# A hybrid decoder step on one core: the mixer works on unnormalised rows, four x tiles accumulate side by side, banks are emptied in another order

## The chip, the cores and the metric

One core of one Trainium2 chip runs one inference step of a decoder layer. The metric is device time of the whole program in microseconds (us), median over runs. A text below calls VectorE DVE, ScalarE ACT, GpSimd POOL, SyncE SP and TensorE PE, as the profile does.

## The reference

288 tokens (256 of a prompt, 32 of 8 short sequences) of width 1024, all float32:

```
proj = rmsnorm(h, g) @ w_in                     # z 512 | xbc 1024 | dt 8 | u 512 | v 512
xbc  = silu(conv_b + sum_k conv_w[k] * xpad[:, k:k + l])      # 4 taps along the tokens
dt   = softplus(dt_raw + dt_bias);  y, state = ssd_chunked(xs, dt, -exp(a_log), B, C, state)
y    = _rms((y + d_skip * xs) * silu(z)) * ssd_norm_g
m    = rmsnorm(gelu(u) * chunk_mix(layernorm(gelu(v))), mlp_out_g)
h    = h + concat(y, m) @ w_out
h    = h + moe(rmsnorm(h))                      # 32 experts, top 4, 12 MB of weights each
h    = h + (p @ w_ple_proj) * sigmoid(rmsnorm(h) @ w_ple_gate)
```

`_rms(x)` is x times the inverse root of its row's mean square. The row's root is one number per token, so it can be multiplied in before or after a product over the width.

## The kernel before

The program is written by hand for five engines. Each has its own list of instructions and goes through it in order; semaphores tie them. PSUM has 8 banks; `plan_psum` lists every use of a bank (a job) in the order of TensorE's list with the number of reads that empty it, and deals the banks out in turn, or to a bank that is named. `open_bank` waits until all reads of the bank's previous job are done, `filled` waits until a bank is written, `stored` until it is emptied.

The mixer runs first, then 32 experts stream through, then the per-layer embedding and the final norm.

- Start: SP loads the rows h (L313 to L315), waits for the eight small parameter rows that ACT's queue loads into `prow` (`par_in`), and then issues w_dt, the x/B/C weights w_xbc in four quarters of 1 MB, w_spatial, and the z, u, v weights. DVE and ACT build the squares, DVE the root and the normalised rows xn; PE transposes `prow` (bank job par) and xn (jobs xT), and DVE's `turned` (L1461) multiplies by the norm's gain into aT.
- PE then projects dt (L648, L665) and the eight x tiles (`project_xbc`, L656: 8 matmuls of 128x288 each over the width). ACT's `store_xbc` (L1164, L1165) copies each tile out of its bank, DVE's `convolve` (L1473 and six L1477) takes the four taps, and ACT's Silu (L1202) closes it.
- Between the tiles lies the decay chain: DVE turns dt into a (L1487 to L1507), PE sums it (job acum, L673; acT, acb2, decs L691; the four acb, L699), DVE writes lmat from the acb banks (L1534, L1537), ACT takes exponentials (L1187 to L1198). The transposes of w_spatial (wT, L706) and of the bias (bT, L710) stand behind acb on PE, and x tiles 4 to 7 behind them.
- Then z of chunk 0 (L725), transposes for the convolution's outputs (L741), the products cb (L748), more transposes (xtm, btm, L756), the sequences' states h0T (L766) with z of chunk 1 and their products into the bank yos (L782), st (L794), the diagonal products yd (L804), yo1, the new states ns (L824), and zuv2 (L834), which is z, u and v of the 32 short rows; v and u follow.
- The experts: SP's `fetch_tile` (L358) keeps eight 2 MB buffers filled; from the first expert on, each fetch waits for PE to have used a tile.

POOL meanwhile builds constants, and when the experts' biases have landed splits them into three bf16 parts (L491 to L495).

Of the kernel before, what the change touches and what calls it, by code (L numbers as in the profile page):

```python
# [19 lines left out]
P = 128  # L20
# [22 lines left out]
def plan_psum():  # L43
# [5 lines left out]
    jobs = [("par", 2, None)]  # L49
# [5 lines left out]
    jobs += [(("xbc", t), 2, None) for t in range(4, 8)] + [("rep", 2, None), (("z", 0), 1, None)]  # L55
# [35 lines left out]
def build(nc, I, O):  # L91
    PS = plan_psum()
    ctx = ExitStack()
    with ctx:
# [54 lines left out]
        xn = view(6912, NCH, D)  # L149
# [87 lines left out]
        def up_cols(x, j, a, hf, n):  # L237
# [13 lines left out]
            "eac_ok end_moe fin_ss fss g_ok g_ready gex gf_in gl_ok h0_in h0t_used hf_out hfin hss ident_ok idle_ok "  # L251
# [3 lines left out]
            "gm_in xact_ok xdtd_ok xn_ok xt_full xt_ready y_full y_ok y_out ygs yn_ok yo_ok ysb_ok z_in")  # L255
# [55 lines left out]
        def _(sp):  # L311
# [121 lines left out]
        def _(pool):  # L433
            n_done = [0]

            def step(ins):
# [6 lines left out]
            pool.dma_start(pb[:, 0:HEADS], I["dt_bias"][0].partition_broadcast(P)).then_inc(S["pb_in"], 16)  # L443
            pool.dma_start(pb[:, HEADS:2 * HEADS], I["a_log"][0].partition_broadcast(P)).then_inc(S["pb_in"], 16)
            pool.dma_start(pb[:, 2 * HEADS:], I["d_skip"][0].partition_broadcast(P)).then_inc(S["pb_in"], 16)
# [38 lines left out]
                               pattern=[[L_S, B_S], [-1, T_S]], channel_multiplier=0).then_inc(S["consts"], 1)  # L484

# [43 lines left out]
            pool.tensor_tensor(wrt[:, :, :], wrt[:, :, :], over(pf[:, :, 7], [P, KD, NE]), ALU.mult).then_inc(S["wrt_ok"], 1)  # L529
# [44 lines left out]
        def _(pe):  # L574
# [17 lines left out]
            keep_clock(24, 7, idle_rows)  # L592
            pe.wait_ge(S["ident_ok"], 1)
            pe.wait_ge(S["par_in"], 16 * 8)
            o = open_bank("par")
            for k in range(KD):
                mm = pe.transpose(o[:, 33 * k:33 * k + 33], prow[0:33, k * P:(k + 1) * P], ident[0:33, 0:33])
            close_bank("par", mm)
# [29 lines left out]
            keep_clock(10, 7, idle_rows)  # L628
# [15 lines left out]

            o = cleared("dtT")
# [3 lines left out]
            close_bank("dtT", mm)  # L649

            def project_xbc(ts):
                for t in ts:
                    o = open_bank(("xbc", t))
                    for k in range(KD):
                        pe.wait_ge(xbc_in[k // 2], 16)
                        mm = pe.matmul(o[:, 0:T], w_xbc[:, k, t * P:(t + 1) * P], aT[:, k, :],  # L656
                                       start=(k == 0), stop=(k == KD - 1))
                    close_bank(("xbc", t), mm)

            project_xbc((0,))  # L660
# [6 lines left out]
            project_xbc((1, 2))  # L667
# [25 lines left out]
            project_xbc((3,))  # L693
# [8 lines left out]
            pe.wait_ge(S["wmask"], 1)  # L702
            for q in range(2):
                o = open_bank(("wT", q))
                for j in range(4):
                    mm = pe.transpose(o[:, j * P:(j + 1) * P], wsp[:, 4 * q + j, :], ident[:, :])  # L706
                close_bank(("wT", q), mm)
            pe.wait_ge(S["bs_in"], 16)
            o = open_bank("bT")
            close_bank("bT", pe.transpose(o[:, 0:MHEADS], bsn[0:MHEADS, :], ident[0:MHEADS, 0:MHEADS]))  # L710
            project_xbc(range(4, 8))
# [57 lines left out]
            h0_rows(0)  # L769
            h0_rows(1)  # L770
            for b in range(0, B_S, 2):
                if b + 2 < B_S:
                    h0_rows(b + 2)
                    h0_rows(b + 3)
# [347 lines left out]
        def _(act):  # L1122
# [55 lines left out]
            for t in (1, 2, 3):  # L1178
                store_xbc(t)
# [215 lines left out]
        def _(dve):  # L1395
# [149 lines left out]
            for t in range(4, 8):  # L1545
                convolve(t)
# [464 lines left out]
```

## Time and profile before

| | us |
|---|---|
| median of 3 runs | 1163.11 |
| lowest, highest | 1161.58, 1163.46 |
| the profiled execution's own time | 1164.74 |
| its span, first to last instruction | 1163.0 |
| PE busy in the span | 1096.3 |
| DVE, ACT, POOL busy in the span | 388.0, 142.8, 33.3 |

The profile is one execution. Its views are the chain of work that ended last, a timeline per engine, the waits by releaser, the busy time of stretches ("windows"), and the DMA issues with their time to landing. A busy time counts an engine as busy in which something ran at all, also where it ran at a low clock.

### The profile page before, as it was taken

To read this page: it belongs to the slowest core of one execution; us is meant where nothing else is said; L and a number is where in the kernel's file an instruction comes from. 1 tells how busy PE (TensorE), PEld (TensorE's weight loads), DVE (VectorE), ACT (ScalarE), POOL (GpSimd) and SP (SyncE) were. 2 spreads that over 40 slices of the span, in tenths; PEclk is the share of its full clock that TensorE was granted. 3 is DMA by queue.
4 is the path that set the end of the run, shared out by engine and by line. 5 is a ranking of instruction groups with operands and counts; after the bars stand their busy time and mean duration, and the time that the engine had idled before them with its cause. 6 is when DMAs were issued, how large, how long until landed. Compare 5 with 4: busy or idle time off the path is not lost.

```text
span 1163.0 us, 16351 instructions
## 1 busy us (share of the span) xinstructions
PE 1096.3 (94%) x6471; PEld 446.0 (38%) x6475; DVE 388.0 (33%) x988; ACT 142.8 (12%) x320; POOL 33.3 (3%) x81
## 2 busy tenths in 40 slices
PE   8699999999999999989898899999999898989896
PEld 4465445334343333333333233334333333333332
DVE  3756657233223131313131123222313131313155
ACT  2232113101010001000000100001000000000022
POOL 2300121000000000000000000000000000000000
PEclk9799999999999999999999899999999999999999
DMA  7830693999999999999999999999999999999941
GB/s 266 290 149 9 220 405 118 429 428 427 427 427 427 426 429 429 428 429 428 428 428 428 428 427 427 428 425 431 429 428 429 428 429 428 428 429 428 417 165 41
DMA packets 42334, 433.88 MB, mean 373 GB/s; under 512 B 6691, under 2 KB 7851, under 8 KB 17720
## 3 DMA queue, kind: packets, MB, share of 16 engines
q1 hardware_dynamic: 40224, 428.74, 88.1%
q0 software_dynamic: 1488, 4.48, 1.2%
q8 instruction: 25, 0.41, 0.1%
q10 hardware_dynamic: 584, 0.14, 0.1%
q14 instruction: 13, 0.11, 0.0%
HBM read 429.04 MB, written 4.30 MB: 373 GB/s over the span
## 4 chain that ended last, share of the span: by engine, by line
PE 67%; DMA 27%; DVE 3%; ACT 1%; issue 1%; ACTq 0%; SPq 0%; DVEq 0%
PE bank L1016 27%; DMA ring<-in_w_up_dram 25%; PE bank L1062 12%; PE bank L1000 6%; PE bank L623 5%; PE bank L725 4%; PE bank L984 3%; PE bank L656 2%; DMA ring<-in_w_in_dram 1%; PE bank L1046 1%; DVE arena L1477 1%; PE bank L1091 1%; PE bank L908 1%; PE bank L605 1%; PE bank L981 1%
## 5 line engine op out<-in xcount | busy, mean ns | idle before, releaser
L1016 PE MATMUL bank<-ring,aT 128*64 128x512 f32 x1536 | 348.7, 599 | 27.9 <-DMA ring<-in_w_up_dram 27.6
L1016 PEld LDWEIGHTS bank<-ring,aT 128*64 128x64 f32 x1536 | 106.6, 137 | 254.3 <-issue 200.5
L1062 PE MATMUL bank<-ring,arena 128*64 128x512 f32 x768 | 169.6, 594 | 0.2
L1887 DVE TENSOR_TENSOR h<-h,bank 128x512 f32<-128x512 f32 (+1 forms) x96 | 65.7, 684 | 179.4 <-PE bank L1000 177.1
L1016 PE MATMUL bank<-arena,aT 128*64 128x512 f32 x512 | 115.7, 596 | 3.4 <-DMA arena<-in_w_up_dram 3.4
L1904 DVE TENSOR_SCALAR arena<-bank 128x256 f32<-128x256 f32 x64 | 27.2, 425 | 236.6 <-PE bank L1016 235.4
L1913 DVE COPY aT<-bank 64x512 f32<-64x512 f32 x32 | 22.2, 694 | 245.0 <-PE bank L1062 245.0
L1333 ACT ACTIVATE arena<-arena 128x256 f32<-128x256 f32 x64 | 26.7, 417 | 549.8 <-DVE arena L1904 549.7
L1062 PEld LDWEIGHTS bank<-ring,arena 128*64 128x64 f32 x768 | 53.8, 137 | 100.9 <-issue 98.2
L1000 PE MATMUL bank<-aT,arena 128*128 128x512 f32 (+1 forms) x192 | 83.5, 622 | 1.4 <-DVE aT L1913 0.9
L1016 PEld LDWEIGHTS bank<-arena,aT 128*64 128x64 f32 x512 | 35.3, 136 | 77.7 <-issue 69.8
L623 PE MATMUL bank<-ring,aT 128*128 128x512 f32 (+1 forms) x192 | 63.9, 596 | 0.0
L984 PE MATMUL bank<-aT,arena 128*128 128x64 bf16 x1536 | 57.7, 192 | 0.0
L1062 PE MATMUL bank<-arena 128*64 128x512 f32 x256 | 56.3, 592 | 0.0
L984 PEld LDWEIGHTS bank<-aT,arena 128*128 128x128 bf16 x1536 | 54.7, 98 | 0.0
L981 PE MATMUL bank<-aT,arena 96*128 96x64 bf16 x256 | 50.3, 196 | 0.0
L1000 PEld LDWEIGHTS bank<-aT,arena 128*128 128x128 f32 (+1 forms) x192 | 22.7, 161 | 61.6 <-issue 58.9
L1346 ACT ACTIVATE aT<-bank 64x512 f32<-64x512 f32 x32 | 18.9, 590 | 220.4 <-PE bank L1062 220.4
L725 PE MATMUL bank<-ring,aT 128*128 128x512 f32 x96 | 42.9, 597 | 0.0
L623 PEld LDWEIGHTS bank<-ring,aT 128*128 128x128 f32 (+1 forms) x192 | 25.5, 163 | 33.3 <-issue 33.1
L656 PE MATMUL bank<-aT,ring 128*128 128x288 f32 x128 | 35.2, 436 | 1.7 <-DMA ring<-in_w_in_dram 1.7
L981 PEld LDWEIGHTS bank<-aT,arena 96*128 96x128 bf16 x256 | 25.1, 98 | 26.0 <-issue 26.0
(331 smaller groups left out, 741.7 us busy)
## 6 DMA issues: line engine op xcount, KB each, us to landing
ring<-in_w_up_dram SPq DMA_DIRECT2D x96, 2048.0 KB, 32.6
ring<-in_w_down_dram SPq DMA_DIRECT2D x48, 2048.0 KB, 33.3
arena<-in_w_up_dram SPq DMA_DIRECT2D x32, 2048.0 KB, 33.0
arena<-in_w_down_dram SPq DMA_DIRECT2D x16, 2048.0 KB, 33.6
ring<-in_w_in_dram SPq DMA_DIRECT2D x3, 2048.0 KB, 13.1
ring<-in_w_in_dram SPq DMA_DIRECT2D x4, 1024.0 KB, 8.7
ring<-in_w_out_dram SPq DMA_DIRECT2D x1, 4096.0 KB, 13.9
ring<-in_w_ple_gate_dram SPq DMA_DIRECT2D x2, 2048.0 KB, 13.5
```

What stands on the lines that cost most here:

```text
L623: mm = pe.matmul(out, src[:, k, TOK[c]], w[:, k, 512 * f:512 * f + 512], start=start, stop=stop)
L656: mm = pe.matmul(o[:, 0:T], w_xbc[:, k, t * P:(t + 1) * P], aT[:, k, :], start=(k == 0), stop=(k == KD - 1))
L725: mm = pe.matmul(bank[PS[(tag, c)][0]][:, :], aT[:, k, TOK[c]], w_zuv[n][:, k, :], start=(k == 0), stop=(k == KD - 1))
L981: pe.matmul(out, mbs[0:96, cols], sel[0:96, x, 2, :], start=True, stop=False)
L984: mm = pe.matmul(out, mbf[:, c, t, cols], sel[:, x, c, :], start=False, stop=(c == 1 and t == 2))
L1000: mm = pe.matmul(o[:, :] if c < 2 else o[T_S * f:T_S * f + T_S, :], gselT[:, TOK[c]], ysb[:, 512 * f:512 * f + 512], start=True, stop=True)
L1016: mm = pe.matmul(bank[n][CAP * hf:CAP * hf + CAP, :], xT[:, odd, 2 * j + a, :], up_cols(x, j, a, hf, n), start=False, stop=(j == 3 and a = ...
L1062: mm = pe.matmul(bank[4][CAP * hf:CAP * hf + CAP, :], actT[:, b, t, :], tile_of(x, UP_TILES + t)[:, 1024 * b + 512 * hf:1024 * b + 512 * h ...
L1333: act.activation(sq[:, 256 * n:256 * n + 256], sg[:, 256 * n:256 * n + 256], ACT.Sigmoid, scale=ALPHA).then_inc(S["sig_ready"], 1)
L1887: tt(part, part, bank[5 + j % 2][at:at + ROWS[c], :], ALU.add).then_inc(s_free[j % 2], 1)
L1904: ts(sg[:, half], cols[:, :, 0], LIMIT, None, ALU.min).then_inc(S["g_ready"], 1)
L1913: dve.tensor_copy(ysb[CAP * odd:CAP * odd + CAP, 512:1024], bank[4][CAP:2 * CAP, :]).then_inc(S["ysb_ok"], 1)
```

## The change

The mixer works on raw rows. PE transposes h as it has landed; no xn is made. The row's root rs_x goes into each reader of a projection: a row of 288 roots (`rsb`, made by ones x diagonal on PE and copied by ACT) multiplies the x tiles, which DVE's new `scale_xbc` takes out of their banks in place of ACT's two copies; dt, z, u and v get it as a scalar operand; the bank zuv2 is scaled in place by DVE. SP's wait for the parameters is gone, and w_dt goes behind the four quarters of w_xbc. x tiles 0 to 3 run side by side: k 0 and 1 of all four, k 2 and 3 of all four, then the rest of each. The transposes of w_spatial and of the bias stand ahead of acum, decs is read early, and the banks from z on are dealt out anew. POOL's three small loads and the load of `gmoe` (before on ACT's queue) wait for the rows.

```diff
-    jobs += [("dtT", 1, None), (("xbc", 0), 2, None), ("dt", 3, None), (("xbc", 1), 2, None), (("xbc", 2), 2, None)]
-    jobs += [("acum", 2, None), ("acT", 1, None), ("acb2", 8, None), ("decs", 1, None), (("xbc", 3), 2, None)]
+    jobs += [(("xbc", t), 2, None) for t in range(4)] + [("rsb", 1, None), ("dtT", 1, None), ("par", 2, None), ("dt", 3, None)]
+    jobs += [(("wT", q), 1, None) for q in range(2)] + [("bT", 1, None)]
+    jobs += [("acum", 2, None), ("acT", 1, None), ("acb2", 8, None), ("decs", 1, None), (("xbc", 4), 2, None)]
     jobs += [(("acb", c, g), 5, None) for c in range(2) for g in range(GROUPS)]
-    jobs += [(("wT", q), 1, None) for q in range(2)] + [("bT", 1, None)]
-    jobs += [("yos", 4, 6), (("z", 1), 1, 7)]
-    jobs += [(("h0T", b), 1, b % 6) for b in range(B_S)]
-    jobs += [(("st", c), 1, None) for c in range(2)]
-    jobs += [(("yd", 0), 1, None), (("yd", 1), 1, None), ("yo1", 1, None), (("yd", 2), 1, None)]
+    jobs += [("yos", 4, 6), (("z", 1), 1, 1)]
+    jobs += [(("h0T", b), 1, (2, 3, 4, 5)) for b in range(B_S)]
+    jobs += [(("st", c), 1, (7, 0)) for c in range(2)]
+    jobs += [(("yd", 0), 1, 2), (("yd", 1), 1, 3), ("yo1", 1, 4), (("yd", 2), 1, 5)]
...
-            sp.wait_ge(S["par_in"], 16 * 8)
+            for q in range(4):
+                sp.dma_start(w_xbc[:, 2 * q:2 * q + 2, :], w_in[:, 2 * q:2 * q + 2, SSD:o]).then_inc(xbc_in[q], 16)
             with nc.allow_non_contiguous_dma(reason="eight dt columns"):
                 sp.dma_start(w_dt, w_in[:, :, o:o + HEADS]).then_inc(S["dt_in"], 16)
-            for q in range(4):
-                sp.dma_start(w_xbc[:, 2 * q:2 * q + 2, :], w_in[:, 2 * q:2 * q + 2, SSD:o]).then_inc(xbc_in[q], 16)
...
+            for c in range(NCH):
+                pool.wait_ge(x_in[c], 16)
+            pool.dma_start(pb[:, 0:HEADS], I["dt_bias"][0].partition_broadcast(P)).then_inc(S["pb_in"], 16)
...
             for c in range(NCH):
-                pe.wait_ge(S["xn_ok"], c + 1)
+                pe.wait_ge(x_in[c], 16)
                 for hf in range(2):
-                    transposed(("xT", c, hf), xn, c, 4 * hf)
+                    transposed(("xT", c, hf), h, c, 4 * hf)
...
+            project_xbc(range(4), range(0, 2))
+            project_xbc(range(4), range(2, 4))
+            pe.wait_ge(S["rdiag_ok"], NCH)
+            o = open_bank("rsb")
...
             pe.wait_ge(S["dt_in"], 16)
...
+            project_xbc((0,), range(4, 8))
...
+            project_xbc((1, 2, 3), range(4, 8))
...
+            def decode_rows(b):
+
                 stored(pe, ("h0T", b))
                 stored(pe, ("h0T", b + 1))
...
+            for b in range(0, B_S, 2):
+                project_step("z", 0, 1, b)
+                project_step("z", 0, 1, b + 1)
+                h0_rows(b)
+                h0_rows(b + 1)
+                if b:
+                    decode_rows(b - 2)
...
+            decode_rows(B_S - 2)
...
-            for t in range(5, 8):
-                store_xbc(t)
-                conv_silu((t - 1,))
-            conv_silu((7,))
+            conv_silu(range(8))
...
+            def scale_xbc(t):
+
+                o = filled(dve, ("xbc", t))
+                tt(xp[:, t, 3:T_PROMPT + 3], o[:, 0:T_PROMPT], rsb[:, 0:T_PROMPT], ALU.mult).then_inc(freed(("xbc", t)), 1)
+                tt(xps[:, t, 3:, :], o[:, T_PROMPT:T].rearrange("p (b s) -> p s b", b=B_S),
+                   rsb[:, T_PROMPT:].rearrange("p (b s) -> p s b", b=B_S), ALU.mult).then_inc(freed(("xbc", t)), 1)
...
             for t in range(4, 8):
+                scale_xbc(t)
                 convolve(t)
```

In the order that the program gives, TensorE between the decay sums and x tile 6, before (L691 decs, L656 an x tile, L699 the four acb, L706 wT, L710 bT):

```order
L691 MATMUL bank7<-seq_s,arena 128x8 x4
L656 MATMUL bank0<-aT,ring 128x288 x8
L699 MATMUL bank1<-arena,ones 128x512
L699 MATMUL bank2<-arena,ones 128x512
L699 MATMUL bank3<-arena,ones 128x512
L699 MATMUL bank4<-arena,ones 128x512
L706 MATMUL bank5<-ident,arena 128x128 x4
L706 MATMUL bank6<-ident,arena 128x128 x4
L710 MATMUL bank7<-ident,arena 128x8
L656 MATMUL bank0<-aT,ring 128x288 x8
L656 MATMUL bank1<-aT,ring 128x288 x8
```

The same place in the changed kernel (L692 wT, L696 bT, L720 decs, L651 an x tile, L728 acb; left out are acum, acT and acb2):

```order
L692 MATMUL bank7<-ident,arena 128x128 x4
L692 MATMUL bank0<-ident,arena 128x128 x4
L696 MATMUL bank1<-ident,arena 128x8
...
L720 MATMUL bank5<-seq_s,arena 128x8 x4
L651 MATMUL bank6<-aT,ring 128x288 x8
L728 MATMUL bank7<-arena,ones 128x512
L728 MATMUL bank0<-arena,ones 128x512
L728 MATMUL bank1<-arena,ones 128x512
L728 MATMUL bank2<-arena,ones 128x512
L651 MATMUL bank3<-aT,ring 128x288 x8
L651 MATMUL bank4<-aT,ring 128x288 x8
```

bT no longer takes the bank that held decs, and x tile 5 now follows acb directly.

TensorE from the last state products to zuv2, before (L782 the last products into yos, L794 st, L804 yd, L813 yo1, L824 ns, L834 zuv2):

```order
L782 MATMUL bank6<-arena 32x256 x4
L794 MATMUL bank1<-arena 128x256 x2
L794 MATMUL bank2<-arena 128x256 x2
L804 MATMUL bank3<-arena 128x64 x8
L804 MATMUL bank4<-arena 128x64 x8
L813 MATMUL bank5<-arena 128x256 x2
L804 MATMUL bank6<-arena 32x64 x8
L824 MATMUL bank7<-arena 128x512
L824 MATMUL bank0<-arena 128x512
L824 MATMUL bank1<-arena 128x512
L824 MATMUL bank2<-arena 128x512
L834 MATMUL bank3<-ring,aT 32x512 x24
```

In the changed kernel (L816 st, L796 yos, L827 yd, L836 yo1, L847 ns, L857 zuv2):

```order
L816 MATMUL bank7<-arena 128x256 x2
L816 MATMUL bank0<-arena 128x256 x2
L796 MATMUL bank6<-arena 32x256 x4
L827 MATMUL bank2<-arena 128x64 x8
L827 MATMUL bank3<-arena 128x64 x8
L836 MATMUL bank4<-arena 128x256 x2
L827 MATMUL bank5<-arena 32x64 x8
L847 MATMUL bank3<-arena 128x512
L847 MATMUL bank4<-arena 128x512
L847 MATMUL bank5<-arena 128x512
L847 MATMUL bank6<-arena 128x512
L857 MATMUL bank7<-ring,aT 32x512 x24
```

The yos bank is closed behind st instead of ahead of it, and the first three ns products take the banks (3, 4, 5) of the second yd, yo1 and the third yd, where they took 7, 0 and 1.

## Rows read from the trace of the kernel before

**Rows 1.** Windows: length, busy per engine, PEclk, DMA share, GB/s; the expert stage.
```profile
196.00:200.00 4.00, 4.00 (x20) 1.23 (x20) 4.00 (x6) 2.41 (x3) 0.00 (x0) 1.00 0.00 0
196.00:1105.00 909.00, 870.86 (x5406) 323.32 (x5405) 239.05 (x539) 80.98 (x186) 0.00 (x0) 1.00 1.00 425
```
**Rows 2.** Timeline of SP's queue: start us, us; fetches at the first expert.
```profile
186.17 17.80 SPq L358 DMA_DIRECT2D ring<-in_w_up_dram  x3
```
**Rows 3.** Chain of work that ended last, 8 to 33 us: start us, us, what.
```profile
12.02 13.06 DMA ring<-in_w_in_dram
...
26.97 0.31 DVE small L1487 x3
...
32.02 0.19 DVE small L1507
```
**Rows 4.** Waits of PE, 20 to 60 us: total, times, longest.
```profile
PE bank L710 <- ACT decs L1198: 9.3, 1, 9.3
```
**Rows 5.** Windows of L656 alone: busy PE, PEld, then PEclk, DMA share, GB/s.
```profile
54.20:61.20 7.00, 6.99 (x17) 5.15 (x18) 0.59 0.39 107
61.20:72.80 11.60, 11.60 (x48) 8.74 (x46) 1.00 0.00 1
```
**Rows 6.** Timeline of PE, 72 to 108 us: start, us, what, idle before.
```profile
72.95 7.13 PE L725 MATMUL bank<-ring,aT 128*128 128x512 f32 x16
...
80.80 1.30 PE L748 MATMUL bank<-arena 128*128 128x128 f32 x12
...
85.97 1.94 PE L766 MATMUL bank<-ident,ring 128*128 128x128 f32 x16 [1.76 <-ACT arena L1227]
...
101.06 3.68 PE L804 MATMUL bank<-arena 128*128 128x64 f32 x32
...
107.67 7.07 PE L834 MATMUL bank<-ring,aT 128*32 128x512 f32 x48
```
**Rows 7.** Timeline of ACT: second square of x, last xtm copy.
```profile
9.05 1.06 ACT L1148 ACTIVATE arena<-h 32x1024 f32<-32x1024 f32 x1 [1.11 <-DMA h<-in_x_sample_dram]
...
84.22 0.58 ACT L1219 ACTIVATE arena<-bank 32x512 f32<-32x512 f32 x1
```
**Rows 8.** Windows: the DMA in steady flow, and PE's clock around 85 us.
```profile
15.00:17.00 2.00, 2.00 (x14) 1.28 (x14) 2.00 (x4) 0.26 (x1) 0.00 (x0) 1.00 1.02 418
84.00:86.00 2.00, 0.24 (x3) 0.06 (x1) 1.97 (x6) 1.75 (x7) 0.35 (x1) 1.00 0.58 185
```
**Rows 9.** DMA issues, 10 to 30 us: KB, median us to landing; w_dt.
```profile
ring<-in_w_in_dram SPq DMA_DIRECT2D x1, 32.0 KB, 2.2
```
**Rows 10.** Timeline of PE, 19 to 27 us: the dt products.
```profile
19.15 1.16 PE L648 MATMUL bank<-aT,ring 128*8 128x288 f32 x16
...
26.20 0.67 PE L665 MATMUL bank<-arena 128*128 128x8 f32 x6
```
**Rows 11.** Timeline of DVE, 33 to 48 us.
```profile
33.34 1.17 DVE L1473 TENSOR_SCALAR arena<-arena,pf 128x256 f32<-128x256 f32 x2
...
39.48 0.16 DVE L1516 COPY small<-bank 128x16 f32<-128x16 f32 x1
...
39.75 0.69 DVE L1522 TENSOR_TENSOR arena<-bank,arena 128x512 f32<-128x512 f32 x1
40.36 0.63 DVE L1473 TENSOR_SCALAR arena<-arena,pf 128x256 f32<-128x256 f32 x2
...
42.64 1.34 DVE L1527 SCALAR_TENSOR_TENSOR arena<-bank,small,negm_s 32x32 f32<-32x32 f32 x8
...
46.24 1.10 DVE L1537 SCALAR_TENSOR_TENSOR arena<-bank,small,negm 128x128 f32<-128x128 f32 x4
```
**Rows 12.** Timeline of POOL: the first of two subtractions.
```profile
34.54 1.84 POOL L492 TENSOR_TENSOR ring<-ring 128x768 f32<-128x768 f32 x1
```
**Rows 13.** Timeline of DVE, 99 to 109 us: yos, and the last yd.
```profile
99.37 0.86 DVE L1591 COPY arena<-bank 32x256 f32<-32x256 f32 x2 [7.21 <-PE bank L782]
...
108.03 0.67 DVE L1612 TENSOR_TENSOR arena<-arena,bank 32x512 f32<-32x512 f32 x1
```

More of the change, by code:

```diff
@@ L643, in cleared, with project_xbc @@
                 return o
+            def project_xbc(ts, ks=range(KD)):
+                for t in ts:
+                    o = open_bank(("xbc", t)) if ks[0] == 0 else bank[PS[("xbc", t)][0]]
+                    for k in ks:
+                        pe.wait_ge(xbc_in[k // 2], 16)
+                        mm = pe.matmul(o[:, 0:T], w_xbc[:, k, t * P:(t + 1) * P], aT[:, k, :],
+                                       start=(k == 0), stop=(k == KD - 1))
+                    if ks[-1] == KD - 1:
+                        close_bank(("xbc", t), mm)
+            for c in range(NCH):
+                for hf in range(2):
+                    stored(pe, ("xT", c, hf))
+            project_xbc(range(4), range(0, 2))
+            project_xbc(range(4), range(2, 4))
+            pe.wait_ge(S["consts"], N_CONST)
+            pe.wait_ge(S["rdiag_ok"], NCH)
+            o = open_bank("rsb")
+            for c in range(NCH):
+                mm = pe.matmul(o[:, TOK[c]], ones[0:ROWS[c], :], rdiag[0:ROWS[c], c, 0:ROWS[c]], start=True, stop=True)
+            close_bank("rsb", mm)
+            pe.wait_ge(S["dt_in"], 16)
             o = cleared("dtT")
@@ L649, in _ @@
             close_bank("dtT", mm)
[L651 to L660, printed above, removed]
+            pe.wait_ge(S["par_in"], 16 * 7)
+            o = open_bank("par")
+            for k in range(KD):
+                mm = pe.transpose(o[:, 33 * k:33 * k + 33], prow[0:33, k * P:(k + 1) * P], ident[0:33, 0:33])
+            close_bank("par", mm)
+            project_xbc((0,), range(4, 8))
             pe.wait_ge(S["sel8_ok"], 1)
@@ L700, in _ @@
                 close_bank(("acb", q // GROUPS, q % GROUPS), mm)
[L702 to L711, printed above, removed]
+            project_xbc(range(5, 8))
             for n in (("wT", 0), ("wT", 1), "bT"):
@@ L767, in h0_rows @@
                 close_bank(("h0T", b), mm)
[L769 to L774, printed above, removed]
-                project_step("z", 0, 1, b)
-                project_step("z", 0, 1, b + 1)
+            def decode_rows(b):
                 stored(pe, ("h0T", b))
@@ L1184, in _ @@
                    .then_inc(freed(("wT", q)), 1)
+            o = filled(act, "decs")
+            act.activation(decs[:, :, :].rearrange("p t b -> p (t b)"), o[:, 0:32], ACT.Exp).then_inc(freed("decs"), 1)
             act.wait_ge(S["dec_in"], 1)
@@ L1196, in _ @@
             act.activation(lmat_s, lmat_s, ACT.Exp).then_inc(S["lexp"], 1)
-            o = filled(act, "decs")
-            act.activation(decs[:, :, :].rearrange("p t b -> p (t b)"), o[:, 0:32], ACT.Exp).then_inc(freed("decs"), 1)
             def conv_silu(ts):
@@ L1202, in conv_silu @@
                     act.activation(xact[:, t, :], xact[:, t, :], ACT.Silu).then_inc(S["xact_ok"], 1)
-            store_xbc(4)
-            conv_silu(range(4))
-            for t in range(5, 8):
-                store_xbc(t)
-                conv_silu((t - 1,))
-            conv_silu((7,))
+            conv_silu(range(8))
+            act.wait_ge(S["rs_ok"], 1)
             o = filled(act, ("z", 0))
-            act.activation(zs[:, 0, :], o[:, :], ACT.Silu).then_inc(freed(("z", 0)), 1)
+            act.activation(zs[:, 0, :], o[:, :], ACT.Silu, scale=rs_x[:, 0:1]).then_inc(freed(("z", 0)), 1)
             for hf in range(2):
@@ L1231, in gelu @@
                 o = filled(act, (name, c))
[L1232 removed]
+                act.activation(dst[:, c, :], o[:, :], ACT.Gelu_apprx_tanh, scale=rs_x[:, c:c + 1]).then_inc(freed((name, c)), 1)
             for b in range(B_S):
@@ L1239, in _ @@
             o = filled(act, ("z", 1))
-            act.activation(zs[:, 1, :], o[:, :], ACT.Silu).then_inc(freed(("z", 1)), 1)
+            act.activation(zs[:, 1, :], o[:, :], ACT.Silu, scale=rs_x[:, 1:2]).then_inc(freed(("z", 1)), 1)
             def y_squares(c):
@@ L1481, in convolve @@
                             last[n] = put(ins)
+            stored(dve, "rsb")
+            scale_xbc(0)
             dve.wait_ge(S["pb_in"], 48)
@@ L1495, in _ @@
             dve.wait_ge(S["dtadd"], 1)
-            step(ts(dta, dtc, -1.0, None, ALU.add))
+            n = put(ts(dta, dtc, -1.0, None, ALU.add))
+            scale_xbc(1)
+            scale_xbc(2)
+            after(n)
             dve.wait_ge(S["dtln"], 1)
@@ L1650, in _ @@
             new_states(0)
+            after(n_rep)
+            o = filled(dve, "zuv2")
+            three = slice(0, 3 * T_S)
+            ts(o[three, :], o[three, :], rs_x[three, 2:3], None, ALU.mult).then_inc(S["zuv_ok"], 1)
             gated_y(2)
@@ L1931, in _ @@
             dve.memset(npf[0:1, 7:8], 0.0).then_inc(S["moe_done"], 1)
-            turned("nT", 8, [(c, hf) for c in ORDER for hf in range(2)])
+            turned("nT", 7, [(c, hf) for c in ORDER for hf in range(2)])
             dve.wait_ge(S["fss"], 1)
```

132 lines of the change are left out of this document (67 added, 65 removed).

## The prediction, made before the changed kernel ran

> **What bounds the kernel now.** I read the windows first. Over the expert stage the DMA is busy all the time at 425 GB/s and PE runs beside it, so the weights' stream sets that stage's length [rows 1]. But just ahead of it the DMA moves nothing: its share is 0.00 from 196 to 200 us, and SP's fetches of that stretch wait for PE to use up tiles [rows 1, 2]. So the stream begins when PE reaches the first expert, at about 196 us, and whatever the mixer ends earlier comes off the end of the program one for one. It is settled at a few places before 108 us.
>
> The chain of work shows the front: 13 us for the last quarter of w_xbc, which lands at 25.1, then dt to a on DVE [rows 3]. Then one wait stands out: PE sits idle 9.3 us, until 54.0, because the transposed bias wants bank 7, which holds decs, and ACT reads decs only behind all its decay exponentials [rows 4]. The matmuls after it run at a mean granted clock of 0.59, 17 records in 7.0 us; after 61.2 it is 1.00, and an x tile (16 records of the 48 in 11.6 us) takes 3.87 us [rows 5]. The first tile after the idle time took 7.0 us, 3.1 more. From 72.95 PE is nearly without gaps: products cb start at 80.80, the states at 85.97 after an idle 1.76 us, yd at 101.06, zuv2 at 107.67 [rows 6]. From zuv2 on the changed kernel has the same order of the same products.
>
> **The sum, as a new timetable of these points.**
>
> *Start.* The rows of x are there by 9.05 us [rows 7]. PE now turns them straight away; the square sums, the root and xn (which end in DVE's part of the chain) are off its path. Two transposed chunks and their evictions later, at about 12, aT is ready.
>
> *Weights.* SP no longer waits for the parameters; the quarters stand right behind x. 4.19 MB at 418 GB/s are 10.0 us [rows 8]. If they start as x's bytes end, about 7 us, and land 1 to 2 us after their last byte, all four are in by 18.5. The dt columns, 8 words of each of 1024 rows, now come behind them: 2.2 us alone [rows 9], so 20.5. Bounds: 18.5, if they overlap the last quarter, and 22.5, if they and POOL's moved small loads (their packets mix into the weights') cost another 2. I take 20.5. PE is not waiting in vain: 16 matmuls for the first half of tiles 0 to 3 are 7.8 us, from 12 to 19.8.
>
> *PE to a.* From 20.5: the clearing matmul and the dt product 1.5, the parameters' eight transposes 0.6, the second half of tile 0 1.9, dt 0.6 [rows 5, 10]: dt is full at 25.1, where DVE read it at 26.97. DVE's chain from there took 5.2 us to the end of a (to 32.2) [rows 3] and now has two `scale_xbc` more.
>
> *A scale.* No row has one: 256 columns out of PSUM times a row in SBUF, and 32 more. A 512-column product of PSUM and SBUF takes 0.69, a 128-column one about 0.27 (four in 1.10) [rows 11], so the pair lies between 0.3 and 0.8; I take 0.5, nearer the 256-column size, with the second one largely overlapped. Eight are 4.0 us on DVE against eight pairs of copies off ACT. A is then ready at 25.1 + 5.2 + 1.0 = 31.3. a's broadcast and the sequence copies took 1.1 (32.2 to 33.34) [rows 3, 11]; with tile 3's scale, 0.5, and the bias's short copy, 0.2, DVE stands at 33.1, the start of the second convolution. PE with tiles 1 to 3 and wT, bT is there at 32.4, so it hardly waits for a.
>
> *POOL.* A convolution takes 2.3 us (40.36 to 42.64), but that second one took 6.1 (33.34 to 39.48) [rows 11], while POOL's two subtractions of 1.84 us ran [rows 12]. The bias words that start POOL's block now land some 4.5 us earlier, as does all of DVE's work, so they meet again. I charge the whole 3.8; it lies between 0 (block off DVE's path) and 3.8. The convolution ends at 33.1 + 2.3 + 3.8 = 39.2.
>
> *DVE to the last tile.* acum, acT 0.9; acb2 1.3; convolution 2.3; the four acb blocks 4.8 (1.10 each and their copies); convolution 2.3; then four times scale and convolution, 2.8 each, 11.3. Sum 22.9: DVE ends at 62.1. PE meanwhile, from a at 33.3 (half of POOL's toll is in it): about 4.3 us of small products around tile 4 and ahead of z, four tiles 15.5, z 7.1 [rows 5, 6], 60.2; the two transposed halves about 1.0, 61.2. No bank holds it: bT's, decs', acT's and acb2's are free by then. So the 9.3 us idle and the 3.1 us of low clock are gone, and **DVE is late next**: cb needs the last Silu, 0.5 behind DVE, 62.6. That is 18.2 earlier than 80.80.
>
> *To the states.* cb and the transposes are 3.4 us of work (5.17 to 85.97 less the idle 1.76) [rows 6]. z of chunk 1 now stands first and needs only the bank of the last xtm, copied by 84.80 [rows 7], 4.0 after cb's start: 66.6 against 85.97, 19.4 earlier. The idle 1.76 shrinks to 0.6. The z, u, v weights and the states land well before (SP's issues all move up with the queue; the states only need POOL's stores, which move up too).
>
> *The price of the new order.* From 85.97 to 101.06 PE has 15.1 us of work, unchanged: yos is full at 81.7. But yos was read at 99.37 and is now closed last, 1.7 later relative to PE. DVE needs from there to the end of its last yd addition 9.3 us (99.37 to 108.70) [rows 13], so until 91.0. PE has yd, yo1 and yd, 5.5 us, until 87.2; then the first ns waits for bank 3, the third for bank 5, which that last addition empties. Two ns are 0.6: zuv2 starts at 91.6, against 107.67. From yos to zuv2 it is 9.9 us, where st's end to zuv2 was 6.6: 3.3 of the 19.4 are given back. PE idles 3.3 of the 4.4 us after 87.2. DVE's in-place scale of zuv2 (about 0.7, as the 512-column row [rows 11]) and its new wait shift ACT's three reads; behind ACT stands v, behind DVE the second state block, and both end before PE finishes u.
>
> Sum: **16.1 us earlier** at zuv2 and so at the end. The profiled execution took 1164.7, its span 1163.0, hence 1148.6 for it; it lies 0.14% above the median of 1163.1, so I forecast a median of 1147.0.
>
> **A rule against it.** Where PE idled 9.3 us its clock was at the lower level; after 1.76 idle us it was still 1.00 [rows 5, 8]. The new wait for banks lies between. If the clock fell there, it would cost the 3.1 us more of the tile after the idle time [rows 5], in zuv2. The Trainium skill (TensorE: Matmul & The Clock Gate, What's actually happening) has the array fall to 1.2 GHz after sustained idleness; by that rule the time is the first rival's. No row here shows a wait of this length.
>
> **Rivals.**
> 1. *The clock falls in the wait ahead of zuv2.* For: PE nearly idle. Against: the ns products lie between. 3.1 more: 1150.1. Chance 0.18.
> 2. *PE sets the pace to cb, not DVE*: POOL's block meets DVE where nothing is lost. cb starts at 61.2 instead of 62.6, so 1145.6. The Trainium skill (SBUF — State Buffer, Who interferes with whom) lets a DVE instruction with one SBUF input run beside POOL; the scales, reading PSUM, are such. Against: convolutions and the dt arithmetic fill most of those microseconds. Chance 0.08.
> 3. *Weights come late*: x or dt delayed by the queue that is now full behind them, by 2 to 5 us (dt at 22.5 to 25.5): 1149 to 1152. For: DVE's chain hangs on dt. Chance 0.12.
> 4. *Slower: the clock stays low through the whole projection.* The tiles are now fed in halves as weights land, with waits around 12 and 20 us. Each of 8 tiles costs 3.1 more and z 7 more, 32 us on PE's 61.2: cb at 93.2 instead of 80.80, less 1.2, plus 3.3, 14.5 slower, 1178. It needs over 17.5 us lost by PE (16.1 and the 1.4 that DVE hides), nearly six tiles. Against: a wait of 1.76 us left the clock up [rows 8]. Chance 0.02.
> 5. *The gain is real but doesn't carry*, 1163: the DMA would have to hold the experts' start. Its share of 0.00 at 196 speaks against. Chance 0.02.
>
> My forecast has 0.58. Its own range is 1144.0 to 1149.5 (POOL 0 to 3.8, of which 1.4 counts; dt 2 earlier or later). For 8 in 10 I reach to the clock rival and half of the third: 1143.5 to 1153.5. A difference under 0.2% (2.3 us) is no change here. Faster by more: 0.96; within: 0.02; slower: 0.02.
>
> **What the profile of after would show.** Right: the last quarter landed near 18.5 and dt's product near 20.5; no idle time of PE behind wT and bT; DVE busy without a gap from 25 to 62; cb near 62.6, yd near 81.7, an idle time of some 3 us ahead of zuv2, zuv2 near 91.6, the first expert near 180.5, and the same length from there. Wrong: xbc tiles at the low clock, a scale well over 0.5 us, or a start of the experts that doesn't move with zuv2.

## The result: 4.5 us faster, where 16 were forecast

In six runs each the changed kernel takes 1158.51 us (1157.28 to 1158.76) and the kernel before 1163.05 us; the ratio is 0.9961 with an interval of 0.9948 to 0.9974. A repeat gave 1159.09 us and 0.9962 (0.9947 to 0.9976). The forecast was 1147.0 in a range of 1143.5 to 1153.5: the direction came out, the size did not.

The profiled execution took 1157.28 us, its span 1155.5. First the expert stage, in the windows (length, busy time per engine, PEclk, DMA share, GB/s), as in [rows 1].

```profile
188.80:1097.80 909.00, 870.01 (x5409) 323.10 (x5408) 239.04 (x539) 81.31 (x186) 0.00 (x0) 1.00 1.00 425
```

The stream again moves 425 GB/s. The first expert begins at 189.28 us, where it began at 196.51, and from there to the end both kernels need the same time, 966.2 and 966.5 us. So the gain carries one for one, and everything that is missing went astray ahead of the experts. The timeline of PE shows where (start, duration, line, what, and the idle time before it with what ended it).

```profile
20.63 0.94 PE L665 MATMUL bank<-arena,ones 128*128 128x128 f32 x6
21.50 0.39 PE L642 MATMUL bank<-arena 128*128 128x512 bf16 x1
...
25.56 0.67 PE L684 MATMUL bank<-arena 128*128 128x8 f32 x6
...
36.51 0.58 PE L702 MATMUL bank<-small,upper 128*128 128x8 f32 x4 [3.24 <-DVE arena L1480]
...
40.84 5.94 PE L651 MATMUL bank<-aT,ring 128*128 128x288 f32 x16
...
67.68 1.30 PE L768 MATMUL bank<-arena 128*128 128x128 f32 x12
...
71.83 1.95 PE L745 MATMUL bank<-ring,aT 128*128 128x512 f32 x4 [0.73 <-ACT arena L1225]
...
86.38 0.64 PE L796 MATMUL bank<-arena 128*32 128x256 f32 x8
...
93.80 1.75 PE L847 MATMUL bank<-arena 32*128 32x512 f32 x4 [1.14 <-DVE arena L1639]
96.47 2.08 PE L847 MATMUL bank<-arena 32*128 32x512 f32 x4 [0.91 <-DVE arena L1639]
98.47 9.06 PE L857 MATMUL bank<-ring,aT 128*32 128x512 f32 x48
```

The 9.3 us of [rows 4] are gone. In their place PE has two smaller waits for DVE: 3.24 us ahead of a's first product, and 1.14 and 0.91 us ahead of the first and the third ns product. The work around them is slow: tile 4 takes 5.94 us where 3.87 is the length at full clock, four ns products take 1.75 and 2.08 us in two pairs where all four take 1.14 with no wait between them (e2 below), and zuv2 9.06 where it was 7.07 [rows 6]. The windows of the same kernel, columns as above, show the clock.

```profile
34.00:36.00 2.00, 0.00 (x0) 0.00 (x0) 1.90 (x5) 0.00 (x0) 1.64 (x3) 1.00 1.05 385
38.00:40.00 2.00, 2.00 (x25) 1.88 (x21) 2.00 (x9) 0.00 (x0) 1.06 (x2) 0.50 1.05 388
...
94.00:96.00 2.00, 1.55 (x4) 0.35 (x3) 1.93 (x4) 0.34 (x3) 0.00 (x0) 0.93 0.00 0
96.00:98.00 2.00, 1.53 (x4) 0.50 (x4) 1.97 (x7) 0.88 (x4) 0.00 (x0) 0.50 0.00 0
```

PEclk is 1.00 while PE idles (34 to 36), and 0.50, which is 1.2 GHz, soon after it works again. By the windows of 2 us it stays there from 37.7 to 44.5 and from 95.7 to 102.5 us, about 6.8 us each time. So the first pair of ns products, which ended at 95.6, ran at full clock, and its 1.75 us are not the clock's. These products of 32 rows overlap: in the kernel before a record of them lasts 0.59 to 0.69 us, and all eight are done in 1.14. Here the banks come free one by one, and less of that overlap is left. The second pair and zuv2 ran at the low clock; e5 below shows what that cost.

Why did DVE let PE wait at 33 us? Its timeline at that place:

```profile
29.47 0.74 DVE L1518 TENSOR_SCALAR small<-small 128x24 f32<-128x24 f32 x1
...
30.57 0.41 DVE L1479 TENSOR_TENSOR arena<-bank,arena 128x256 f32<-128x256 f32 x1
...
31.02 0.92 DVE L1523 TENSOR_SCALAR small<-small 128x24 f32<-128x24 f32 x1
...
32.19 0.69 DVE L1525 TENSOR_TENSOR small<-small 128x24 f32<-128x24 f32 x1
32.92 0.30 DVE L1526 RECIPROCAL small<-small 128x24 f32<-128x24 f32 x1
33.25 1.35 DVE L1527 TENSOR_TENSOR small<-small 128x24 f32<-128x24 f32 x1
34.64 0.85 DVE L1528 TENSOR_TENSOR small<-small 128x24 f32<-128x24 f32 x1
```

and that of POOL:

```profile
29.36 0.82 POOL L496 CAST ring<-ring 128x768 bf16<-128x768 f32 x1 [6.80 <-DMA ring<-in_b_down_dram]
30.26 1.64 POOL L497 TENSOR_TENSOR ring<-ring 128x768 f32<-128x768 f32 x1
31.97 0.87 POOL L498 CAST ring<-ring 128x768 bf16<-128x768 f32 x1
32.92 1.64 POOL L499 TENSOR_TENSOR ring<-ring 128x768 f32<-128x768 f32 x1
34.63 0.82 POOL L500 CAST ring<-ring 128x768 bf16<-128x768 f32 x1
```

The 24-column steps take 0.17 to 0.18 us elsewhere, the reciprocal 0.30 (both in e1). Here five of them each end when a POOL instruction ends, within 0.05 us: 30.21 behind 30.18, 31.94 behind 31.90, 32.88 behind 32.84, 34.60 behind 34.56, 35.49 behind 35.45. The scale at 30.57, which reads PSUM and one row of SBUF, took its usual 0.41 in the middle of POOL's 1.64. The reciprocal kept its 0.30 too, though POOL's subtraction began with it at 32.92; in e10, a repeat of this kernel, it ran at 31.23 in the middle of a POOL instruction from 31.03 to 32.71, again in 0.30. The steps that are held are two `tensor_scalar` and three `tensor_tensor` with both inputs in SBUF, and they are not slowed in proportion to their size; each is held until POOL's instruction is over. (One `tensor_tensor` that was issued in the same moment as POOL's cast, at 31.97, got through in 0.18.) The five cost 4.55 us where 0.90 is usual: 3.65 us on the way to a (five steps, not the seven of e1's text below). By the Trainium skill (SBUF — State Buffer, Who interferes with whom) DVE and GpSimd share one pair of SBUF ports under an exclusive lock, a DVE instruction with at most one SBUF input outside the two-port modes doesn't contend, and `tensor_scalar`, as at 29.47 and 31.02, can be in such a mode. The trace agrees: the scale (0.41) and the reciprocal (0.30), with one SBUF input each, kept their usual length.

### The profile page after: what moved, and what is told of

It is laid out like the page before. It is cut to its first block, busy times and chain, and to the rows that moved or that the text cites. A ratio compares the mean times of both kernels' runs of the same rounds, so it can differ in the third digit from the quotient of the medians.

```text
span 1155.5 us, 16346 instructions
## 1 busy us (share of the span) xinstructions
PE 1097.1 (95%) x6463; PEld 447.1 (39%) x6467; DVE 389.9 (34%) x1006; ACT 141.8 (12%) x307; POOL 33.5 (3%) x82
## 4 chain that ended last, share of the span: by engine, by line
PE 70%; DMA 26%; DVE 2%; ACT 1%; issue 1%; DVEq 0%; SPq 0%; ACTq 0%
PE bank L1039 27%; DMA ring<-in_w_up_dram 26%; PE bank L1085 12%; PE bank L1023 6%; PE bank L628 5%; PE bank L745 4%; PE bank L1007 3%; PE bank L651 2%; PE bank L1069 1%; PE bank L610 1%; PE bank L594 1%; PE bank L1114 1%; PE bank L857 1%; PE bank L1004 1%; PE bank L1075 1%
## 5 line engine op out<-in xcount | busy, mean ns | idle before, releaser
L628 PEld LDWEIGHTS bank<-ring,aT 128*128 128x128 f32 (+1 forms) x192 | 25.5, 163 | 33.3 <-issue 33.1
L651 PE MATMUL bank<-aT,ring 128*128 128x288 f32 x128 | 34.1, 426 | 0.0
```

The costliest lines, as they stand in the source:

```text
L628: mm = pe.matmul(out, src[:, k, TOK[c]], w[:, k, 512 * f:512 * f + 512], start=start, stop=stop)
```

## The experiments

Each ran for five rounds with the kernel before beside it. The kernel before took 1163.58 us (11 runs) in the first group, 1163.56 (11) in the second and 1163.01 (12) in the third. "First expert" is the start of the first record of `expert up` in the profiled execution.

| kernel | median us | ratio to before (interval) | first expert |
|---|---|---|---|
| changed | 1158.51 | 0.9961 (0.9948 to 0.9974) | 189.3 |
| e1 bias words early | 1151.85 | 0.9905 (0.9890 to 0.9920) | 182.7 |
| e2 other banks for ns | 1153.16 | 0.9910 (0.9892 to 0.9928) | 185.4 |
| e3 both | 1145.83 | 0.9854 (0.9836 to 0.9873) | 177.8 |
| e4 before, decs alone | 1153.09 | 0.9921 (0.9905 to 0.9937) | 184.8 |
| e5 clock held | 1152.40 | 0.9903 (0.9888 to 0.9917) | 186.5 |
| e6 bias words late | 1154.05 | 0.9920 (0.9906 to 0.9934) | 185.8 |
| e7 e3, tile 4 split | 1144.57 | 0.9845 (0.9828 to 0.9862) | 177.0 |
| e8 e3, tiles in turn | 1156.06 | 0.9946 (0.9931 to 0.9962) | 188.0 |
| e9 e7, dt sooner | 1144.41 | 0.9839 (0.9826 to 0.9852) | 176.1 |
| e10 changed, again | 1159.09 | 0.9962 (0.9947 to 0.9976) | 190.6 |
| e11 e7, again | 1144.73 | 0.9840 (0.9827 to 0.9853) | 176.9 |

### e1: the bias words early

```
+            bu = I["b_up"][0].rearrange("e (q n) -> (e q) n", n=512)
             for q in range(4):
+                if q == 2:
+                    sp.dma_start(bup_f[:, 0:512], bu).then_inc(S["bup_in"], 16)
+                    sp.dma_start(bup_f[:, 512:768], ...
                 sp.dma_start(w_xbc[:, 2 * q:2 * q + 2, :], ...
```

The two fetches leave their old place behind the z weights, and in POOL's program the mask of w_spatial moves behind the block.

> The changed kernel; the bias words (b_up, b_down) are fetched behind the second quarter of w_xbc, and POOL's block on them (two subtractions of 1.64 us among casts) runs ahead of its mask of w_spatial. Theory POOL: the block slowed DVE's 24-column steps to a (7 of them took 0.7 to 1.35 us in place of 0.18), a was 3.1 us late, PE waited 3.24 us for it, and after the wait ran 6.5 us at half clock. With the block at about 14 to 21 us, where DVE has little, those steps take 0.2 us each, a is ready near 32.5 in place of 35.9, PE waits under 0.5 us, the clock stays at 1.00, tile 4 takes 3.9 in place of 5.9 us, cb starts near 62.5 in place of 67.7, and the median falls by about 5, to 1153.5. Rival tables: the steps wait for ScalarE's Exp and Ln tables, not for POOL. Then a stays at 35.9, and the time at 1158.5.

POOL's block now ran from 15.83 to 21.87 us. DVE's steps to a, and below them PE's tile 4 and cb:

```profile
31.07 0.17 DVE L1524 TENSOR_SCALAR small<-small 128x24 f32<-128x24 f32 x1
...
32.04 0.18 DVE L1528 TENSOR_TENSOR small<-small 128x24 f32<-128x24 f32 x1
```

```profile
36.49 4.15 PE L652 MATMUL bank<-aT,ring 128*128 128x288 f32 x16
...
61.53 1.30 PE L769 MATMUL bank<-arena 128*128 128x128 f32 x12
```

a is ready at 32.9 in place of 35.9, PE's wait is gone, the clock stays up there, and cb starts at 61.5, 6.1 us sooner. The median is 6.7 us below the changed kernel's, more than the 5 expected. The tables of ScalarE are out as a cause: nothing of them changed. The ns waits (1.14 and 0.24 us) and the half clock in zuv2 (8.58 us) stayed.

### e2: ns on banks that are free

```
-    jobs += [(("ns", 0, t), 4, None) for t in range(4)] + [("zuv2", 3, None), (("v", 0), 1, None)]
+    jobs += [(("ns", 0, t), 4, (1, 6, 7, 0)[t]) for t in range(4)] + [("zuv2", 3, 2), (("v", 0), 1, 3)]
```

The second four go to 4, 5, 1, 6, v of chunk 1 to 7, hf to 0, u to 2 and 3.

> The changed kernel; the first four state products go to banks 1, 6, 7, 0 in place of 3, 4, 5, 6, and what follows is dealt so that nothing meets a bank that DVE has not read. Theory banks: the 2.05 us that PE waited for DVE's diagonal additions, and the 6.5 us at half clock behind it (zuv2 9.06 in place of 7.07 us), are both gone; zuv2 ends near 101 in place of 107.5, and the median falls by about 6.5, to 1152. Rival DVE: DVE's own run of additions and state updates sets the end of this stage, so PE only waits later (for the second block of states or for y), and the median falls by under 2, to 1157 or more.

```profile
95.01 1.14 PE L847 MATMUL bank<-arena 32*128 32x512 f32 x8
96.08 7.07 PE L857 MATMUL bank<-ring,aT 128*32 128x512 f32 x48
```

No wait, 1.14 us for all four products and 7.07 for zuv2: the waits, the slow pairs and the low clock are all gone, so this run doesn't tell them apart. zuv2 ended at 103.1 and not at 101, since in this execution PE had waited 4.17 us for a and tile 4 took 6.86. The median fell by 5.3.

### e3: both

> Both edits, the early bias words and the banks. If both theories hold the gains add: cb near 62.5, zuv2's end near 96, first expert near 178, median 1147, which is what was forecast for the changed kernel. If only POOL's holds 1153, if only the banks' 1152; if the DMA holds the experts' start instead, the first expert moves and the end does not, about 1152 or more.

1145.83 us: the two gains add up, 12.7 us together against 6.7 and 5.3 alone. That this is near the forecast's 1147.0 does not confirm its sum. cb starts at 62.46, where the forecast had 62.6, but zuv2 at 88.44, 26.0 us behind cb, where it had 29.0: the forecast had priced a wait for banks that e3 no longer has. And here tile 4 was slow with no wait ahead of it:

```profile
35.72 5.84 PE L652 MATMUL bank<-aT,ring 128*128 128x288 f32 x16
...
62.46 1.30 PE L769 MATMUL bank<-arena 128*128 128x128 f32 x12
```

```profile
33.00:35.00 2.00, 1.75 (x34) 1.47 (x35) 1.91 (x9) 0.31 (x1) 0.00 (x0) 1.00 1.05 386
...
37.00:39.00 2.00, 2.00 (x6) 1.35 (x5) 2.00 (x12) 0.00 (x0) 0.00 (x0) 0.50 1.07 390
```

PE is listed as busy for 1.75 of the 2 us ahead of it, with 34 small products (8 to 128 columns wide), and still the clock went down. In e1, with the same order of products, it did not; nor did it behind the same small products in the kernel before, e4, e6 and e8.

### e4: the kernel before with one line moved

```
+            o = filled(act, "decs")
+            act.activation(decs[:, :, :].rearrange("p t b -> p (t b)"), o[:, 0:32], ACT.Exp)...
             act.wait_ge(S["dec_in"], 1)
             act.activation(eac, acum, ACT.Exp)...
```

The same two lines leave their old place behind the decay exponentials.

> The kernel before, with one move: ScalarE reads decs' bank ahead of its decay exponentials, not behind them. Theory: the 9.3 us wait of PE for bank 7 and the low clock behind it are most of what there was to gain. PE goes on at 44.7, tile 4 takes 3.9 us, cb starts near 69.6 in place of 80.8, and the median falls by 11, to 1152: this one line then gains more than the whole change. Rival: DVE or the convolutions behind it take the wait's place, and the gain is under 6, 1157 or more.

```profile
41.93 0.66 PE L706 MATMUL bank<-ident,arena 128*128 128x128 f32 x4 [0.88 <-DVE arena L1527]
...
43.46 0.19 PE L710 MATMUL bank<-ident,arena 8*128 8x8 f32 x1 [0.87 <-ACT decs L1187]
...
69.05 1.30 PE L748 MATMUL bank<-arena 128*128 128x128 f32 x12
```

The 9.3 us shrink to 0.87, cb starts at 69.05, 11.75 sooner, and the median is 10.5 below the kernel before's. The clock was not all won: behind these two short waits, which lie among small products, it was 0.50 from 44.0 to 47.4 us, and tiles 4 to 7 took 17.48 us where four tiles at full clock take 15.5. It stayed up behind the 1.76 us ahead of h0T, as in the kernel before [rows 6, 8]. One read moved ahead of the decay exponentials gains more than twice what the whole change gains.

### e5: the waits left, the clock held

```
+            open_bank("acT")
+            hold_clock(24, PS["acT"][0])
             pe.wait_ge(S["a_ok"], 1)
...
+                    if bh == 0 and t in (0, 2):
+                        open_bank(("ns", 0, 3))
+                        hold_clock(10 if t == 0 else 14, PS[("ns", 0, 3)][0])
```

`hold_clock` issues products of 256 bf16 columns that nobody reads; 4 more stand ahead of tile 4.

> The changed kernel with 52 added products of 256 columns whose result nobody reads: 24 ahead of the wait for a, 4 ahead of tile 4, 10 and 14 ahead of the first and third state products. The waits for DVE stay as they are. Theory clock: the half clock behind the two waits is a cost of its own, apart from the idle time, 3.2 us at each place (6.5 us of half clock), because PE had little to do there. With the clock held tile 4 takes 3.9 and zuv2 7.1 us, as after no wait, and the median falls by 4 to 6, to 1153.5. Rival: DVE is the bound in both places and only the idle time grows when PE is faster: under 2, 1157 or more.

```profile
33.02 2.79 PE L601 MATMUL bank<-ones 128*128 128x256 bf16 x24
37.16 0.58 PE L711 MATMUL bank<-small,upper 128*128 128x8 f32 x4 [1.35 <-DVE arena L1494]
...
40.59 5.73 PE L658 MATMUL bank<-aT,ring 128*128 128x288 f32 x16
...
93.33 1.76 PE L861 MATMUL bank<-arena 32*128 32x512 f32 x4
...
96.66 1.13 PE L861 MATMUL bank<-arena 32*128 32x512 f32 x4
97.72 7.07 PE L871 MATMUL bank<-ring,aT 128*32 128x512 f32 x48
```

Half a success. At the ns products the clock stayed at 1.00. zuv2 took 7.07 us, so the 2.0 us there were the clock's alone. The first pair of ns products took 1.76 as in the changed kernel, the second 1.13 in place of 2.08. So the low clock costs 0.95 and 1.99 us, 2.9 together, at this place. The rest of the 3.83 us of the ns products is there at full clock too: a pair by itself takes as long as all four together. zuv2 still began only 0.3 us sooner behind cb (30.5 us against 30.8), since the fillers ran until 96.7 and DVE's last diagonal had ended at 96.0. Ahead of tile 4 it didn't work: 24 products filled most of the wait, but 1.35 us of idle time and 3 us of small products were left, and tile 4 took 5.73. The median fell by 6.1. Of that the two profiles show 2.8 ahead of the first expert; the part behind it was 964.9 us here, 1.3 shorter than in the changed kernel, and why is open; the other 2.0 are the distance of the two profiled executions from their medians. So the gain in the median overstates what the clock was worth.

### e6: the block behind a

```
             pool.wait_ge(S["bup_in"], 32)
+            pool.wait_ge(S["a_ok"], 1)
```

> The changed kernel, with POOL's block on the bias words put behind a: it starts near 33 us and meets DVE's second and third convolution, which is where the forecast had put it. Theory POOL: the block costs DVE about 3.8 us wherever it meets it, but PE only pays ahead of a. a is ready near 32.8 as with the early block, PE doesn't wait for it, DVE's toll falls into the time in which DVE waits for PE anyway (3.5 us), and the median falls by 3 to 5, to 1154.5. Rival: the toll behind a delays the products of tile acb and the cumulative sums as much, and the median stays within 1.5 of 1158.5.

DVE first, then PE:

```profile
33.83 2.69 DVE L1539 COPY arena<-seq_s 32x8 f32<-32x8 f32 x4
...
36.63 2.32 DVE L1492 TENSOR_SCALAR arena<-arena,pf 128x256 f32<-128x256 f32 x2
```

```profile
41.62 1.14 PE L729 MATMUL bank<-arena,ones 32*128 32x512 f32 x8 [1.20 <-DVE arena L1551]
...
64.01 1.40 PE L769 MATMUL bank<-arena 128*128 128x128 f32 x12 [1.26 <-ACT arena L1213]
```

The toll on DVE is as large as ever (four copies 2.69 us in place of 0.73, two steps of the convolution 2.32 in place of 0.63), but PE pays 1.20 and 1.26 us of it: cb starts 2.5 later than in e1 and 3.7 sooner than in the changed kernel. This is the case for which the forecast had charged 1.4. The edit is a single wait, so it shows more plainly than e1, which also moves two fetches and a mask, that it is the meeting with the steps to a that costs.

### e7 and e11: tile 4 between the small products

```
             close_bank("acT", mm)
+            project_xbc((4,), range(0, 4))
             o = open_bank("acb2")
...
-            project_xbc((4,))
+            project_xbc((4,), range(4, 8))
```

> The kernel with the early bias words and the banks (e3_both), with tile 4's sixteen records split: eight between acT and acb2, eight behind decs. In e3_both the clock fell at 36.7 us with no wait ahead of it, behind 3 us of small products, and tile 4 took 5.8 us. Theory: small products hold the clock no better than idle time; between them eight large ones keep it up, tile 4 takes 3.9 us in all, and the median falls by 2, to 1144. Rival: acb2 comes 1.9 us later to DVE, which is then late for the last convolution, and nothing is won, 1146.

```profile
21.68 0.39 PE L643 MATMUL bank<-arena 128*128 128x512 bf16 x1 [1.50 <-DMA ring<-in_w_in_dram]
...
34.80 2.21 PE L652 MATMUL bank<-aT,ring 128*128 128x288 f32 x8
...
38.53 2.21 PE L652 MATMUL bank<-aT,ring 128*128 128x288 f32 x8
...
61.64 1.30 PE L770 MATMUL bank<-arena 128*128 128x128 f32 x12
```

Tile 4 takes 4.4 us in two pieces, and the clock is 1.00 from the first product of x to the first expert. In this execution PE waited 1.50 us for the dt columns, so cb is only 0.8 sooner than in e3, and the medians (1145.83 and 1144.57) are not told apart. The repeat:

> e7_tile4_split once more, beside the others on one chip: 1144.6 again within 1, clock at 1.00 from 12 to 180 us in the profile, first expert near 177.0; against the changed kernel 12 to 14 us faster.

It gave 1144.73 us, 14.4 below the changed kernel of the same group, with the first expert at 176.9 and again no low clock ahead of it.

### e8: tiles 0 to 3 in turn

```
-            project_xbc(range(4), range(0, 2))
-            project_xbc(range(4), range(2, 4))
...
-            project_xbc((0,), range(4, 8))
+            project_xbc((0,))
...
-            project_xbc((1, 2, 3), range(4, 8))
+            project_xbc((1, 2, 3))
```

> e3_both with tiles 0 to 3 one after the other, each over all eight row groups, behind the dt product, in place of side by side as the quarters land. Theory: the 32 records of 8.0 us that PE does while the last quarters land would fall behind 22 us, so a's products start 4 to 6 us later and cb too, PE idles 7 us ahead of dt, and the median rises by 5 to 7 (more if the clock falls in that wait), to 1151 to 1153. Rival: DVE, not PE, sets cb's start, and the rise is under 3.

```profile
15.76 1.24 PE L664 MATMUL bank<-arena,ones 128*128 128x128 f32 x6 [3.33 <-DVE arena L1468]
20.80 0.61 PE L643 MATMUL bank<-arena 128*128 128x512 bf16 x1 [3.80 <-DMA ring<-in_w_in_dram]
...
24.37 6.94 PE L652 MATMUL bank<-aT,ring 128*128 128x288 f32 x16
```

10.2 us slower than e3, more than the 5 to 7: PE waits 3.33 and 3.80 us, and the clock is at 0.50 from 16.4 to 30.1 us, so tile 0 takes 6.94. The four tiles side by side are worth those 8 us of work and also keep the clock. It shows the mechanism of the forecast's slower rival, which the change itself avoids.

### e9: the dt columns sooner

The fetch of `w_dt` moves ahead of the third quarter of w_xbc, otherwise as e7.

> e7_tile4_split with the eight dt columns fetched ahead of the third quarter of w_xbc in place of behind the fourth. In e7 PE waited 1.5 us for them, until 21.7. Theory: dt lands 2 to 4 us sooner, the wait is gone, the third quarter is still there at 22, and everything behind is 1.5 us earlier, 1143. Rival: the two last quarters come 2 us later with the small packets ahead of them, PE waits for them at 22 in place of for dt at 20, and the median stays within 0.5 of e7's.

1144.41 us against e11's 1144.73 in the same group: no difference that these runs can tell, and the theory's 1143 did not come. In the profile the wait for the dt columns is gone, PE does not wait for the last quarters either, and the first expert starts 0.8 sooner. That wait varied without the edit: none in e3, 0.32 us in e1, 0.48 in e11, 1.50 in e7.

### e10: the change once more

> The changed kernel itself, beside the others on one chip. Its profile was 7.5 us shorter than that of the kernel before, its median only 4.5. Theory spread: both kernels vary by 2 us from run to run with what the clock does in the mixer, the kernel before's profiled execution lay high and the changed one's low, so the profile here starts its first expert near 190 and ends 966.4 later, median 1157 to 1159, ratio 0.995 to 0.997. Rival: something of that profile that is not in the others; then a span here far from its first expert plus 966.4.

```profile
35.98 0.99 PE L702 MATMUL bank<-small,upper 128*128 128x8 f32 x4 [3.52 <-DVE arena L1480]
...
99.40 9.41 PE L857 MATMUL bank<-ring,aT 128*32 128x512 f32 x48
```

Both waits and both stretches of low clock are back, the first stretch longer (35.9 to 46.1 us, with 6.62 us for tile 4): first expert at 190.6. Eight runs lie between 1155.0 and 1161.3. So of the 7.5 us between the first two profiles 3.0 were the luck of two executions, and 4.5 is the gain (3.9 in this group). The rest of this one is 967.5 us, one more than usual, with a low clock at 1114 to 1118 us; eleven of the thirteen profiles have 966.2 to 966.7.

## Why the prediction was wrong, step by step

**What bounds the kernel, and that the gain carries**: right, to 0.3 us in the two kernels. In all kernels but e5 and e10 the time from the first expert to the end stays within 0.5 us while its start moves from 176.1 to 196.5.

**Start and weights**: aT was ready at 12.8 in place of 12. PE never waited for a quarter of w_xbc. The dt product with its clearing matmul started at 21.5 in place of 20.5, but not because of the DMA: rsb's product (0.94 us at 20.63) stood ahead of it, and the sum had left it out. dt was full at 26.2 in place of 25.1.

**A scale**: 0.54 us from the start of a pair to its end, against 0.5 (its two steps of 0.42 and 0.20 us overlap a little).

**POOL**: the size was right, the place was wrong, and this is the first step that failed. The forecast put 3.8 us on the second convolution, as in [rows 11], and charged 1.4 of them. But the bias words landed early enough for the block to meet the steps to a: 3.65 us there, none on the convolution, which took 2.4 us. Ahead of a nothing covers DVE. a's last step ended at 35.9 in place of 31.3, PE idled 3.24 us, and the clock fell behind that: 2.1 us more in tile 4, 1.3 more in the small products, a term that the sum put at nothing here. The forecast's own list of what would prove it wrong has it: an x tile at the low clock. On PE's path, which was to reach cb at 61.2, the 3.2 us by which a's products started late (36.5 in place of 33.3, which had half of POOL's toll in it) and these 3.4 us make 67.8, and cb started at 67.68. The forecast said that all of DVE's work and POOL's block move by the same 4.5 us, while its own sum moves the end of a by 0.9 us (32.2 to 31.3) and the second convolution by 0.2 (33.34 to 33.1); it did not write the block's new time (its first subtraction at 30.0, 4.5 ahead of [rows 12]; it ran at 30.26) beside DVE's own timetable (dt read at 25.1, a by 31.3), though both were in it. That the block is what held a is shown by e1 and e6, with cb 6.1 and 3.7 us sooner.

**DVE late next**: it was about as late as PE. DVE's last convolution ended at 66.3 and cb started at 67.68, 5.1 us behind the forecast.

**To the states**: z of chunk 1 started 4.15 us behind cb (4.0 forecast), and yos was full 15.2 us later (15.1). Right.

**The price of the new order**: DVE needed 9.3 us from yos to its last diagonal, as forecast, which then ended at 96.4. The sum had 0.6 us from there to zuv2 for two ns products; it was 2.05. Two by themselves take 1.13 us even at full clock (e5), and the low clock took 0.95 more. This is the second step that failed: the sum let the clock stay up, and the first rival happened. It was well sized: 3.1 us against 0.95 in the ns products and 1.99 in zuv2. zuv2 ended at 107.5 in place of 98.7, which is the 8.8 us that the first expert is late too, against 180.5. e2 removed the whole place, e5 the clock's part of it.

**The sum**: 5.1 us at cb, 0.2 to yos, 1.5 to zuv2 (0.5 for the two products' own length, 0.95 for the clock) and 2.0 in it make the 8.8. The profiled execution ended at 1157.3 where the sum gave 1148.6. The median is 11.5 above the forecast because, besides, the executions of the changed kernel lie on average above the one profiled, and those of the kernel before below.

**The chances**: 0.18 went to the clock in the wait ahead of zuv2, and 0.02 to a low clock through the whole projection; a fall behind the wait for a alone had none. The rule on the clock that the forecast cites (the Trainium skill, TensorE: Matmul & The Clock Gate, What's actually happening) spoke for the low state and was outvoted by one row with 1.76 us of idle time [rows 8]. Both places fell to the low clock in this profile and in its repeat.

## What to carry to other kernels

When a change moves one engine's work earlier, write the new time of every neighbour's block beside it and look at what meets what; a block on a shared resource costs most where the other engine is ahead of a handover. Here it cost nothing where DVE had no work (e1) and 2.5 us at cb behind a (e6), where DVE waits for PE later on. Price a wait of TensorE both ways, as idle time alone and with a stretch of half clock behind it, which cost 3.4 and 2.9 us at the two places here. Large products between small ones went with a clock that stayed up in all three profiles that had them; dummies held it at one of two places. Before a large rewrite, move the one reader that holds the bank: here that alone (1153.1) beat the rewrite (1158.5), and the rewrite with its two new waits taken out (1145.8) beat both.

## What the runs showed of the hardware that was not expected

The clock fell without a wait: in e3, behind some 3 us of small products in which PE was busy for 1.75 of 2 us; with the same order it stayed up in e1, e6 and e8. It fell again ahead of tile 4 in e5, where 24 products of 256 columns had filled the wait, and it stayed up in e7, e9 and e11, in which eight records of an x tile stand between the small ones. What separates e1 from e3 was not found, so it is not shown that the split is what held it; the medians of e3 and e7 are not told apart either. At the ns products the clock fell behind short waits: in all four profiles with 1.13 or 1.14 us of idle time there and a second wait of 0.24 to 0.92 (the changed kernel, e1, e6, e10) the clock fell, and in none of those without a wait.

A DVE step of 24 columns took 1.35 us in the changed kernel, where POOL was in an instruction of 1.64, and 1.52 in e2, where that took 1.68: the price of such a meeting is set by what is left of POOL's instruction and not by DVE's.
